# Spare constant matmuls in the last routing, its last two tiles transposed together, and one affine moved to VectorE

### What does this kernel compute?

```python
h = layer_norm(x, ln_in_g, ln_in_b)
mix = hybrid_mixer(h, ...)                       # ends with  concat(y_a, y_b, y_c) @ w_out
h = layer_norm(DEEPNORM_ALPHA * h + mix, ln_mix_g, ln_mix_b)   # (x - mu) * rsqrt(var + eps) * g + b
logits = h @ router_w + router_b                 # (2048, 32)
probs = softmax(logits)                          # best group of 4 experts, then its top 2 experts
expert_idx, gates = ...
f = grouped_moe(h, expert_idx, gates, w_gate, w_up, w_down)    # rows sorted by expert, SwiGLU per expert
h = layer_norm(DEEPNORM_ALPHA * h + f, ln_ffn_g, ln_ffn_b)
```

### What does the change do?

In the last chunk, TensorE's program gets matmuls whose operands are constants and whose result (PSUM bank 7) nobody reads: 4 after tile 1's logits, 2 after tile 2's transposes, 20 before the last prefix product and 60 after it. A spare is 128x128 weights by 442 columns (`NCON`) in fp32. The transposes of tiles 2 and 3 come one after the other, ahead of both their logits, and ScalarE copies both tiles' logits after both tiles' transposed data. Tile 3's gain and bias are applied by VectorE instead of GpSimd, which goes on to the token lists.

```diff
+WARM_ROWS = (4, 2)
+WARM_ROUTE = 20
+WARM_LIST = 60
...
+    SPARE = 7
...
             def route_transposes(c, i):
                 pe.wait_ge(S["h2_ready"], c * TPC + i + 1)
-                wait(pe, "logits_evac", c * TPC + i)
+                wait(pe, "logits_evac", c * TPC + i - (1 if c == NC - 1 and i == TPC - 1 else 0))
...
+            def spare(n):
+                for _ in range(n):
+                    T.matmul(psum[SPARE][:, 0:NCON], con_s[:, TRI0:TRI0 + P], con_s[:], start=True, stop=True)
...
             mix(NC - 1, 3)
-            for i in range(1, TPC):
-                route_transposes(NC - 1, i)
-                route_logits(NC - 1, i)
-
+            route_transposes(NC - 1, 1)
+            route_logits(NC - 1, 1)
+            pe.wait_ge(S["slots_ready"], 2)
+            spare(WARM_ROWS[0])
+            route_transposes(NC - 1, 2)
+            spare(WARM_ROWS[1])
+            route_transposes(NC - 1, 3)
+            route_logits(NC - 1, 2)
+            route_logits(NC - 1, 3)
+            spare(WARM_ROUTE)
 
             prefix(1)
+            spare(WARM_LIST)
...
                 if i < 2:
                     norm_mix(NC - 1, i + 2)
-                logits_copy(NC - 1, i)
+                    logits_copy(NC - 1, i)
+            logits_copy(NC - 1, 2)
+            logits_copy(NC - 1, 3)
...
             mix_stats(NC - 1, 3)
+            dve.wait_ge(S["norm2"], NT)
+            V.tensor_tensor(res[:, 3, :], res[:, 3, :], rowp[:, 2, :], ALU.mult).then_inc(S["last_scaled"], 1)
+            dve.wait_ge(S["last_scaled"], 1)
+            dve.wait_ge(S["h2_ready"], NT - 1)
+            V.tensor_tensor(res[:, 3, :], res[:, 3, :], rowp[:, 3, :], ALU.add).then_inc(S["h2_ready"], 1)
...
             affine_mix(NC - 1, 2)
-            affine_mix(NC - 1, 3)
             list_entries(0, 1)
```

More of the change, by code:

```diff
@@ L280, in program @@
         "b_norm", "b_sig", "y_done", "pool_y_ready", "yc_done", "mix_ready", "mix_taken",
-        "mix_stat", "norm2", "scaled2", "h2_ready", "logits_ready", "logits_evac",
+        "mix_stat", "norm2", "scaled2", "last_scaled", "h2_ready", "logits_ready", "logits_evac",
         "ln_steps", "mix_steps", "conv_b_steps", "b_norm_steps", "conv_a_steps", "pool_steps", "route_steps",
```

### What did one profiled run look like?

One profiled execution on the slowest core, in us unless ns is written; L12 is line 12 of the kernel. 1 busy time (PEld: TensorE's weight loads), 2 busy tenths in 40 slices (PEclk: granted clock), 3 DMA queues, 4 the chain that ended last, 5 costly groups with the idle time before them and its releaser, 6 DMA issues.

```text
span 1740.1 us, 22590 instructions
## 1 busy us (share of the span) xinstructions
PE 1547.7 (89%) x6600; PEld 1172.2 (67%) x6601; DVE 1240.1 (71%) x1838; ACT 763.3 (44%) x832; POOL 660.8 (38%) x439
## 2 busy tenths in 40 slices
PE   3998999999999998825999999999999999999920
PEld 3777765886588554424878778877878878877810
DVE  4799587998768987545659556588354486588958
ACT  3321211221221021133668666688355577687823
POOL 3560312131210131464437335463334355463515
PEclk9999999999999998857999999999999999999965
DMA  7977551753076321117789956799656687799964
GB/s 276 381 285 302 208 183 49 258 202 145 25 252 208 145 87 59 44 54 254 252 278 350 349 193 231 255 363 378 219 193 204 206 290 268 266 364 378 361 244 180
DMA packets 132554, 401.87 MB, mean 231 GB/s; under 512 B 9600, under 2 KB 11136, under 8 KB 123792
## 3 DMA queue, kind: packets, MB, share of 16 engines
q1 hardware_dynamic: 110688, 325.22, 50.4%
q0 software_dynamic: 14880, 50.44, 11.8%
q10 hardware_dynamic: 6944, 25.69, 3.7%
HBM read 323.13 MB, written 78.71 MB: 231 GB/s over the span
## 4 chain that ended last, share of the span: by engine, by line
PE 73%; DVE 10%; DMA 8%; issue 3%; POOL 2%; ACT 1%; ACTq 0%; DVEq 0%; POOLq 0%; SPq 0%
PE bank L563 12%; PE bank L669 8%; PE bank L667 8%; PE bank L668 8%; PE bank L527 6%; PE bank L529 6%; PE bank L528 6%; PE bank L704 5%; PE bank L705 4%; PE bank L709 4%; DMA piece<-in_w_down 2%; DVE w_lo L1284 2%; PE bank L594 2%; PE bank L691 1%; DMA piece<-in_w_gate 1%
## 5 line engine op out<-in xcount | busy, mean ns | idle before, releaser
L1284 DVE TENSOR_TENSOR w_lo<-piece,w_hi 128x2048 fp32r<-128x2048 f32 x192 | 426.0, 2286 | 9.0 <-DMA token_lists<-entry_s,slot_i 7.2
L900 ACT ACTIVATE w_hi<-piece 128x2048 fp32r<-128x2048 f32 x192 | 361.6, 1912 | 20.7 <-DMA piece<-in_w_down 13.9
L667 PE MATMUL bank<-w_hi,xT_hi 128*128 128x512 f32 x736 | 287.2, 390 | 2.1 <-DVE xT_lo L1288 2.1
L669 PE MATMUL bank<-w_hi,xT_lo 128*128 128x512 f32 x736 | 287.3, 390 | 0.0
L668 PE MATMUL bank<-w_lo,xT_hi 128*128 128x512 f32 x736 | 287.0, 390 | 0.0
L563 PE MATMUL bank<-wout,yT 128*128 128x512 f32 x512 | 229.2, 607 | 3.8 <-DVE res L1109 3.8
L1031 DVE SCALAR_TENSOR_TENSOR bank<-vbuf,par,bank 128x512 f32<-128x512 f32 x348 | 231.6, 750 | 0.1
L527 PE MATMUL bank<-hT_hi,wsp 128*128 128x512 f32 x544 | 217.4, 400 | 5.2 <-DMA wsp<-w_in_split 4.1
L529 PE MATMUL bank<-hT_hi,wsp 128*128 128x512 f32 x544 | 212.8, 391 | 0.0
L528 PE MATMUL bank<-hT_lo,wsp 128*128 128x512 f32 x544 | 212.7, 391 | 0.0
L563 PEld LDWEIGHTS bank<-wout,yT 128*128 128x128 f32 x512 | 98.9, 195 | 124.7 <-issue 119.2
(11 more groups left out here) (186 smaller groups left out, 2169.4 us busy)
## 6 DMA issues: line engine op xcount, KB each, us to landing
piece<-in_w_gate SPq DMA_DIRECT2D x64, 1024.0 KB, 8.4
piece<-in_w_up SPq DMA_DIRECT2D x64, 1024.0 KB, 11.2
piece<-in_w_down SPq DMA_DIRECT2D x64, 1024.0 KB, 12.7
wsp<-w_in_split SPq DMA_DIRECT2D x51, 1024.0 KB, 5.4
w_in_split<-wsp SPq DMA_DIRECT2D x17, 1024.0 KB, 5.7
res<-in_w_in SPq DMA_DIRECT2D x17, 512.0 KB, 8.5
xin<-in_x SPq DMA_DIRECT2D x16, 512.0 KB, 6.0
h_scratch<-xin ACTq DMA_DIRECT2D x16, 512.0 KB, 6.8
```

Of the source, the lines that this page charges most:

```text
L667: T.matmul(bank, lhs_hi, rhs_hi, start=start, stop=False)
L669: return T.matmul(bank, lhs_lo, rhs_hi, start=False, stop=stop)
L900: A.activation(w_hi[p][:], piece[p][:], ACT.Copy).then_inc(S["w_hi_done"], 1)
L1284: V.tensor_tensor(w_lo[p][:], piece[p][:], w_hi[p][:].bitcast(F32), ALU.subtract).then_inc(S["w_lo_done"], 1)
```

### How fast was the old version?

| what | us |
|---|---|
| median of 3 runs | 1742.35 (1740.71 to 1742.67) |
| the profiled execution | 1742.08, its span 1740.1 |
| TensorE matmul busy in the span | 1547.7 (89%) |
| VectorE / ScalarE / GpSimd busy | 1240.1 / 763.3 / 660.8 |
| 16 matmuls of 512 columns, line 563, at 709.71 in the chain that ended last | 6.87 |
| the 8 transposes of the chunk's first tile, line 585, at 716.41 in the timeline | 1.04 |
| one VectorE tensor_tensor of 128x2048 f32, line 1284, mean | 2.286 |
| last copy of logits, line 812, at 754.26 in the timeline | 0.20 |

### Faster or slower?

Change in run time: +0.7%.

The changed kernel takes 1754.82 us (median of 6 runs, 1749.22 to 1758.52) against 1741.53 us (median of 6 runs, 1736.96 to 1742.67) of the kernel before: a ratio of 1.007, 95% interval 1.0052 to 1.0089. It is slower by about 13 us, where a gain of 5 us had been forecast. The profiled execution took 1752.19 us, its span 1750.4 us.

A forecast was written before the change was run, and what follows sets the result against it. The prediction saw TensorE in a chain of short hand-offs with ScalarE and VectorE, its clock halving after about 741.5 us. It summed 1742.35 - 5.1 - 0.5 plus some slack to 1737.2 us, range 1734.5 to 1740.2.

The forecast's parts named there:

- 10.4 us wait: TensorE's wait before the last prefix product; the 20 spares, 7.4 us at full clock or about 9, were to fit in it.
- 10 us before the gathered rows come: After the prefix product: the 60 spares, costing 22 us under a 32.4 us wait, were to end some 10 us early.
- The gain ahead of that: Up to the last logits' copy: 749.3 us instead of 754.46, 5.1 us saved at full clock, 4.2 if it briefly falls.
- further 0.5 us for a faster prefix product: At the last prefix product: a faster product may add 0.5 us to the gain.
- The strongest other way: Clock stays half during spares: 20 take 14.8 us, 60 take 44; near 1750 us; slower by over 0.2% had chance 0.04.
- the forecast's sum: Whole kernel: 1742.35 - 5.1 - 0.5 plus some slack for a short clock fall, 1737.2 us.
- start at half clock, as expected: First expert block: expected at half clock as before, costing little since TensorE then waits for the second block's gather.

### Why was the prediction wrong?

**The main cause: each spare is two instructions, and was priced as one.** The spares therefore last twice as long as was summed up, overrun both waits that were to hide them, and hold back the routing and the first expert block: 1754.82 us against 1741.53, where 1737.2 had been forecast. With the spares of both long runs halved, the kernel took 0.9975 of the time of the one before instead of 1.007. The prediction divided 6.87 us by 16 and called 0.43 us the time of a matmul of 512 columns, hence 0.37 us for 442. The 16 are instructions in the profile; in the source that product is 8 fp32 matmuls, and a single fp32 matmul of the program shows as x2 in the profile (the prefix product, line 636, does so too). The 0.37 us was right for an instruction (the 60 later spares are 120 instructions, and 44.66 us / 120 = 0.372 us), but a spare costs 0.74 us. The Trainium skill, "FP8 and Floating Point Precision", section "TensorE Precision Notes", says that true FP32 takes four passes through the array. If each pass takes a cycle of 2.4 GHz per column, four passes of 442 columns are an estimated 0.737 us; the trace agrees, with 44.66 us / 60 = 0.744 us.

**The 20 spares before the prefix product were said to hide in a 10.4 us wait; they do not.** They had been priced at 7.4 us and last 15.08 us, where VectorE needs about 10 us for its softmax and choice of experts. The prefix product starts 4.8 us after VectorE begins to write the assignments, where the kernel before needs 0.34 us. That is 4.5 us, as much as the change had won up to there. In a kernel with the 60 later spares taken out and the 20 kept, the time was 1744.78 us against 1743.09 us of the kernel before: nothing won.

**The 60 spares after it were said to end 10 us before the gathered rows come; they end after them and even delay them.** They had been priced at 22 us and last 44.66 us, while the kernel before waited 32.4 us there. This is the largest part of the loss: without these 60 the second expert block starts 11.2 us earlier, and the time falls from 1754.82 us (1.0070 of the kernel before) to 1744.78 us (1.0011). Two things come together. TensorE cannot transpose the rows of the first block until the spares are through. And the semaphore increment that permits the first gather stands behind them in TensorE's program, so the gather was issued at 800.31 us, 16 us after its index copy had ended. With the increment alone moved ahead, the gather came 13.4 us sooner, but the first block not at all, and the second by 1.4 us: the time for which the spares occupy TensorE is what counts, the held gather is second.

**The gain ahead of that was nearly right.** 5.1 us had been forecast up to the last logits at full clock, 4.47 were measured, and the clock stayed at full speed as foreseen. Here too the spares were too long: VectorE ended tile 3's gain and bias 27.3 us after the start of the first tile's transposes, where 27.2 had been forecast, but the two spares ahead of tile 3's transposes held these back until 0.99 us after it. Without any spare they began 0.06 us after it; fewer spares there were not tried. The prediction's further 0.5 us for a faster prefix product was right: from its start to VectorE's next step it took 0.72 us against 1.34. What was not foreseen is whose merit the gain is: with no spares at all, 3.86 us of it remain, and the kernel took 1739.69 us against 1743.09.

**The strongest other way came out in its numbers, by another cause.** The prediction's other side had the 20 last 14.8 us and the 60 last 44, if the clock stayed at half, for a time near 1750 us. They lasted 15.08 and 44.66 us, with the clock granted in full all the while (1.00 in both runs of spares). That these numbers agree is luck: half the clock and twice the instructions double the time alike. A slower kernel had been given a chance of 0.04, with the clock as the only condition named; the count of instructions was not among them.

**With the counts halved, the forecast's sum holds.** With 10 and 30 spares in place of 20 and 60, which is the work that the prediction had priced for these two runs, they last 7.66 and 22.42 us, TensorE waits another 2.77 and 10.05 us behind them, and the kernel took 1738.86 us, ratio 0.9975 (0.9958 to 0.9992). That is 4.2 us less than the kernel before, where 5.1 had been forecast. The spares' own part in this is small: against no spares the gather is 1.2 us sooner, and the two times, 1738.86 and 1739.69 us, are not told apart by their intervals. The first block did start at half clock, as expected: its transposes took 1.94 us. In the two kernels without spares behind the prefix product TensorE still waited 1.20 and 0.68 us for the second block's rows, so the slow start cost nothing there. With 30 spares behind it no such wait was left, so there the slow start may have cost a little; no run shows how much.

**What stays open.** Counted from the start of the first tile's transposes, the changed kernel is 10.05 us behind at the second expert block; the profiled spans, counted from the same point, differ by 14.3 us and the medians by 13.3 us. Some 4 us therefore arise later, in the expert blocks: the lag stays near 10 us up to about the middle of them, is 11.8 us from there on, and 14.25 us in the last ones. No run isolated these two steps; in the four other kernels measured the difference between the second block and the end is 0.2 to 3 us, and of the same sign.

### What carries over to other kernels?

Before pricing a filler, count instructions per source operation in the profile: here an fp32 matmul is x2 while an fp32 transpose is x1 (the 8 of a tile are x8), and a filler that is out by two turns a hidden cost into an open one. A filler of fixed length ahead of work that others release has to fit the shortest wait at its longest duration (15.08 us did not fit in 10.4, 7.66 did), and any semaphore increment that others need belongs ahead of it. Take the order and the moved pass alone first: here they brought most of the gain without any spare.

### What did the runs show that was not expected?

- Without a spare, the clock came up after two tiles' transposes back to back: granted 0.98 from 746 to 748 us, where the kernel before, with the same work spread out, stayed at 0.50. That the order of the transposes is the reason is not shown: it is one trace of each, and in the kernel before TensorE was busy for 1.97 us of the 2 us from 744 on, also at 0.50.
- Spares up to the first expert block did not always secure its clock: with the first gather released early, 45 us of spares, the transposes still at 1.04 us, were followed by a mean clock of 0.86 from 812 to 824 us; in the changed kernel, with as many spares, it was 1.00 from 808 to 820 us.
- A semaphore increment is carried out ahead of the matmuls queued before it: in the changed kernel GpSimd's wait for the one behind the 60 spares ended by 799.28 us, while the spares ran on to about 805.6 us.
